# Hybrid trunk with routed experts: a flat run of comparisons, an earlier second gather, and another order inside a round

### Which function is being tuned?

```python
def moe_swiglu(h, w_router, b_router, w_gate, w_up, w_down):      # D = 1024, FFN_EXPERT = 3584
    t = h.reshape(B * S, D)
    probs = jax.nn.softmax(t @ w_router + b_router, axis=-1)
    top_p, top_i = lax.top_k(probs, 2)
    top_p = top_p / jnp.sum(top_p, axis=-1, keepdims=True)
    combine = jnp.sum(jax.nn.one_hot(top_i, 8) * top_p[..., None], axis=1)
    for e in range(8):
        y = y + combine[:, e:e + 1] * swiglu(t, w_gate[e], w_up[e], w_down[e])
```

### What was edited?

- Choices by count: each engine loads all the counts that it needs once, and for a choice it goes through one straight run of conditional branches, lowest width first; nested choices (many tokens or not, slim or not, width) share one run. The bodies come behind the run, and each ends with one jump to the common end. Before, the width was found by halving, with a load of the count at each level, and every level's end was passed on the way out. The choice between sets of large and of usual experts is now made for each set.
- The second set's gather and VectorE's writes of `xq` for it come in the first set's last steps (behind its last step and the down product two back). The turned outputs `yw` no longer share memory with `xq`.
- In a round the first narrow member comes first, then the wide one, then the others. The wait on the gathered rows (`group_x`) moves to the narrow step's `k` loop.
- A wide step does the gate products of all four tiles and then the up products; the gate's slot is freed after the first half.

```diff
-            for i in range(len(places)):
+            for i in [1, 0] + list(range(2, len(places))):
...
-        yw = xq.rearrange("p k s -> p (k s)")[:, 0:TT * D].rearrange("p (t d) -> p t d", t=TT)
+        yw = arena[:, 2048 + KT * 448:2048 + KT * 448 + TT * D].rearrange("p (t d) -> p t d", t=TT)
...
-        def by_width(eng, e, body, widths):
-
-            n = eng.value_load(counts[0:1, e:e + 1] if isinstance(e, int) else counts[0:1, bass.ds(e, 1)],
-                               min_val=0, max_val=S)
-
-            def choose(wider):
-                if len(wider) == 1:
-                    body(e, wider[0])
-                    return
-                half = len(wider) // 2
-                with eng.If(n > wider[half - 1]):
-                    choose(wider[half:])
-                    eng.nop()
-                with eng.Else():
-                    choose(wider[:half])
-                    eng.nop()
...
+        def loaded_counts(eng, places):
+
+            return {p: eng.value_load(counts[0:1, p:p + 1], min_val=0, max_val=S) for p in places}
+
+        def decide(eng, loaded, choice):
+
+
+            name = f"choice{choices.next()}"
+            start = nc.cur_bb
+            bodies = []
+
+            def compare(choice, label):
+                place, options = choice
+                later = []
+                for i, (w, chosen) in enumerate(options[:-1]):
+                    here = nc.cur_bb
+                    rest = f"{label}_over_{w}"
+                    eng.br_cond(loaded[place] > w, rest, f"{label}_{w}")
+                    (later if isinstance(chosen, tuple) else bodies).append((f"{label}_{w}", here, chosen))
+                    nc.switch_bb(rest, parent=here)
+                w, chosen = options[-1]
+                if isinstance(chosen, tuple):
+                    compare(chosen, f"{label}_{w}")
+                else:
+                    here = nc.cur_bb
+                    eng.br(f"{label}_{w}")
+                    bodies.append((f"{label}_{w}", here, chosen))
+                for target, here, chosen in later:
+                    nc.switch_bb(target, parent=here)
+                    compare(chosen, target)
+
+            compare(choice, name)
+            for target, here, body in bodies:
+                nc.switch_bb(target, parent=here)
+                body()
+                eng.br(f"{name}_end")
+            nc.switch_bb(f"{name}_end", parent=start)
...
-                def gather():
-                    pe.wait_ge(group_sel, g + 1)
+                def gather(of):
+                    pe.wait_ge(group_sel, of + 1)
+                    if of:
+                        pe.wait_ge(mulled, units[-1].fill + units[-1].fills)
+                    cols = HALF * (len(GROUPS[1]) - 1) + S if of else base + w
...
                 def step(s):
                     u = units[s]
-                    wg, wu = arrived(s, 0), arrived(s, 1)
...
                     if u.wide:
-                        for ft in range(STEP):
-                            if u.fill + ft >= UB:
-                                pe.wait_ge(mulled, u.fill + ft - UB + 1)
-                            for half, ws in enumerate((wg, wu)):
+                        for half in range(2):
+                            weights_in = arrived(s, half)
+                            for ft in range(STEP):
+                                if half == 0 and u.fill + ft >= UB:
+                                    pe.wait_ge(mulled, u.fill + ft - UB + 1)
                                 dst = ps[:, (u.fill + ft) % UB, half * S:half * S + w]
                                 for k in range(KT):
...
+                                if half:
+                                    ins.then_inc(filled, 1)
+                            owed[0] += 1
+                        return
...
-                gather()
+                if g == 0:
+                    gather(0)
                 for s in range(n + 2):
...
+                    if s == n and g == 0:
+                        gather(1)
                 turn_wide_output()
...
-            by_width(pe, 0, expert, WIDTHS)
-            by_width(pe, THIRD, lambda e, width: groups(width > HALF), [HALF, S])
+            loaded = loaded_counts(pe, [0, THIRD] + SLIM_PLACES + [places[0] for places in GROUPS])
+            decide(pe, loaded, (0, [(w, partial(expert, 0, w)) for w in WIDTHS]))
+            for g in range(2):
+                by_slim = (SLIM_PLACES[g], [(most, (GROUPS[g][0], [(w, partial(group, g, w, most == QUARTER)) for w in WIDE_WIDTHS]))
+                                            for most in (QUARTER, HALF)])
+                decide(pe, loaded, (THIRD, [(HALF, by_slim), (S, partial(any_group, g))]))
```

More of the change, by code:

```diff
@@ L16 @@
 from contextlib import ExitStack
+from functools import partial
 import concourse.bass as bass
@@ L120 @@
 SLIM_FROM = [2, 1]
+SLIM_PLACES = [places[first] for places, first in zip(GROUPS, SLIM_FROM)]
 Unit = namedtuple("Unit", "member round wide fill fills turn down downs")
@@ L819, in hidden @@
                             if ft == 0 and u.round:
-                                last = units[n // EJ * (u.round - 1)]
+                                last = [v for v in units if v.wide][u.round - 1]
                                 act.wait_ge(down_full, last.down + last.downs)
@@ L876, in any_group @@
                     ins.then_inc(any_copied, 1)
[L878 to L886, removed]
+            loaded = loaded_counts(act, [0, THIRD] + SLIM_PLACES)
+            decide(act, loaded, (0, [(w, partial(expert, 0, w)) for w in COARSE]))
+            for g in range(2):
+                by_slim = (SLIM_PLACES[g], [(QUARTER, partial(group, g, True)), (HALF, partial(group, g, False))])
+                decide(act, loaded, (THIRD, [(HALF, by_slim), (S, partial(any_group, g))]))
             act.wait_ge(moe_done, 1)
@@ L911, in step_count @@
             return ft_count(e, STEP * j + STEP - 1)
-        def by_width(eng, e, body, widths):
-            n = eng.value_load(counts[0:1, e:e + 1] if isinstance(e, int) else counts[0:1, bass.ds(e, 1)],
-                               min_val=0, max_val=S)
-            def choose(wider):
-                if len(wider) == 1:
-                    body(e, wider[0])
-                    return
-                half = len(wider) // 2
-                with eng.If(n > wider[half - 1]):
-                    choose(wider[half:])
-                    eng.nop()
-                with eng.Else():
-                    choose(wider[:half])
-                    eng.nop()
[L930 to L935, removed]
+        choices = Count()
@@ L1417, in free_owed @@
                         owed[0] = 0
-                def gather():
-                    pe.wait_ge(group_sel, g + 1)
+                def gather(of):
[3 more added lines that the diff above has]
+                    cols = HALF * (len(GROUPS[1]) - 1) + S if of else base + w
                     for k in range(KT):
                         if k >= UB:
-                            pe.wait_ge(group_x, KT * g + k - UB + 1)
+                            pe.wait_ge(group_x, KT * of + k - UB + 1)
                         for t in range(TT):
-                            ins = pe.matmul(ps[:, k % UB, 0:base + w], xn[:, t, k * P:(k + 1) * P], sel_g[:, t, 0:base + w],
+                            ins = pe.matmul(ps[:, k % UB, 0:cols], xn[:, t, k * P:(k + 1) * P], sel_g[:, t, 0:cols],
                                             start=(t == 0), stop=(t == TT - 1))
+                            if k == t == 0:
+                                free_owed(ins)
                         ins.then_inc(group_gathered, 1)
@@ L1448, in step, with gathered @@
                     u = units[s]
-                    wg, wu = arrived(s, 0), arrived(s, 1)
+                    def gathered(k):
+                        if s == 0:
+                            pe.wait_ge(group_x, KT * g + max(k, u.fill % UB + UB) + 1)
                     if u.wide:
-                        for ft in range(STEP):
-                            if u.fill + ft >= UB:
-                                pe.wait_ge(mulled, u.fill + ft - UB + 1)
-                            for half, ws in enumerate((wg, wu)):
+                        for half in range(2):
[3 more added lines that the diff above has]
+                                    pe.wait_ge(mulled, u.fill + ft - UB + 1)
@@ L1455, in step @@
                                 dst = ps[:, (u.fill + ft) % UB, half * S:half * S + w]
                                 for k in range(KT):
-                                    if s == ft == half == 0:
-                                        pe.wait_ge(group_x, KT * g + max(k, u.fill % UB + UB) + 1)
-                                    ins = pe.matmul(dst, ws[:, k, ft * P:(ft + 1) * P], xq[:, k, base:base + w],
+                                    ins = pe.matmul(dst, weights_in[:, k, ft * P:(ft + 1) * P], xq[:, k, base:base + w],
@@ L1460, in step @@
```

(41 more changed lines are left out.)

### What did one profiled run look like?

How to read it: one execution, slowest core, us unless ns; L and a number is a source line. 1 busy time by engine, 2 the same in 40 slices (tenths; PEclk the granted TensorE clock), 3 DMA queues, 4 the chain that set the end, 5 groups by cost and what they waited for, 6 DMA issues and landing times.

```text
span 1815.8 us, 21547 instructions
## 1 busy us (share of the span) xinstructions
PE 1528.8 (84%) x9442; PEld 1116.4 (61%) x9442; DVE 472.8 (26%) x1037; ACT 152.8 (8%) x380; POOL 33.4 (2%) x72
## 2 busy tenths in 40 slices
PE   4995799999798887958849989988988499888886
PEld 4854388864485664443218776775875288767774
DVE  1656235530257343040011111011001121111112
ACT  1005100000110210001000000000000000000000
POOL 1000000000002000000000000000000000000000
PEclk8996899999899898959969999899999799999998
DMA  9992229865241100807984999999999739999992
GB/s 341 387 392 75 93 108 356 288 264 212 93 142 45 47 1 0 291 35 270 404 301 169 391 394 378 369 395 375 368 394 380 282 143 394 393 394 393 394 395 115
DMA packets 205827, 483.79 MB, mean 266 GB/s; under 512 B 4225, under 2 KB 6682, under 8 KB 205698
## 3 DMA queue, kind: packets, MB, share of 16 engines
q1 hardware_dynamic: 205090, 481.46, 71.0%
q10 hardware_dynamic: 608, 0.47, 0.1%
HBM read 480.86 MB, written 1.05 MB: 265 GB/s over the span
## 4 chain that ended last, share of the span: by engine, by line
PE 67%; DMA 12%; issue 8%; DVE 7%; SPq 4%; ACT 1%; POOL 1%; DVEq 0%; ACTq 0%; POOLq 0%
PE ps L1043 17%; PE ps L1459 15%; DMA ring<-in_moe_w_gate 8%; PE ps L1030 8%; PE ps L1517 4%; PE ps L1470 3%; PE ps L1315 3%; PE ps L1482 3%; SPq L533 3%; DMA ring<-in_moe_w_down 2%; PE ps L1527 2%; PE ps L1075 2%; PE ps L1425 1%; DMA ring<-in_mod_w 1%; DMA ring<-in_attn_w_in 1%
## 5 line engine op out<-in xcount | busy, mean ns | idle before, releaser
L1043 PE MATMUL ps<-hT,ring 128*128 128x256 f32 x1472 | 329.5, 386 | 12.7 <-DVE hT L1781 9.3
L1459 PE MATMUL ps<-arena,ring 128*128 128x208 f32 (+1 forms) x1792 | 305.2, 334 | 38.0 <-issue 38.0
L1459 PEld LDWEIGHTS ps<-arena,ring 128*128 128x128 f32 x1792 | 301.6, 195 | 44.6 <-issue 43.5
L1043 PEld LDWEIGHTS ps<-hT,ring 128*128 128x128 f32 x1472 | 283.0, 193 | 55.8 <-DVE hT L1781 10.2
L1030 PE MATMUL ps<-ring,arena 128*128 128x512 f32 x368 | 159.4, 595 | 1.6 <-DVE arena L1910 1.6
L1517 PE MATMUL ps<-arena,ring 128*128 128x208 f32 (+1 forms) x896 | 149.3, 327 | 0.0
L1517 PEld LDWEIGHTS ps<-arena,ring 128*128 128x128 f32 x896 | 145.2, 190 | 0.9
L1470 PE MATMUL ps<-ring,arena 128*32 128x256 f32 x1792 | 115.1, 415 | 30.9 <-issue 30.9
L1030 PEld LDWEIGHTS ps<-ring,arena 128*128 128x128 f32 x368 | 70.5, 192 | 91.0 <-issue 89.0
L1470 PEld LDWEIGHTS ps<-ring,arena 128*32 128x32 f32 x1792 | 63.5, 119 | 78.8 <-issue 48.3
L1747 DVE SCALAR_TENSOR_TENSOR arena<-ring,cond,arena 128x512 f32<-128x512 f32 x140 | 105.3, 752 | 5.0
(11 more groups left out here) (315 smaller groups left out, 1080.5 us busy)
## 6 DMA issues: line engine op xcount, KB each, us to landing
ring<-in_moe_w_gate SPq DMA_DIRECT2D x56, 2048.0 KB, 19.4
ring<-in_moe_w_up SPq DMA_DIRECT2D x56, 2048.0 KB, 19.8
ring<-in_moe_w_down SPq DMA_DIRECT2D x56, 2048.0 KB, 19.6
ring<-in_mod_w SPq DMA_DIRECT2D x24, 2048.0 KB, 17.1
ring<-in_mlstm_w_in SPq DMA_DIRECT2D x8, 2048.0 KB, 8.6
ring<-in_attn_w_in SPq DMA_DIRECT2D x6, 2048.0 KB, 20.0
ring<-in_ffn_w_gate SPq DMA_DIRECT2D x5, 2048.0 KB, 13.1
ring<-in_ffn_w_up SPq DMA_DIRECT2D x5, 2048.0 KB, 12.2
```

What stands on the lines that cost most here:

```text
L1043: ins = pe.matmul(dst, w[:, k, c * P:(c + 1) * P], hT[:, k, :], start=(k == 0), stop=(k == KT - 1))
L1459: ins = pe.matmul(dst, ws[:, k, ft * P:(ft + 1) * P], xq[:, k, base:base + w], start=(k == 0), stop=(k == KT - 1))
```

### How fast was the old version?

| | |
|---|---|
| median of 3 runs | 1819.04 us (1817.61 to 1819.21) |
| the profiled execution, its own time | 1817.54 us |
| its span in the profile | 1815.8 us |
| TensorE busy, weight loads busy | 1528.8 us (84%), 1116.4 us (61%) |
| VectorE, ScalarE, GpSimd busy | 472.8, 152.8, 33.4 us |
| mean granted TensorE clock | 0.918 |
| moved by DMA | 483.79 MB, 266 GB/s on the mean |
| first set, first gather to last spread | 941.29 to 1422.28 us |
| second set, the same | 1449.42 to 1802.72 us |
| DMA share in 940-960 and 960-980 us | 0.17, 0.07 |
| DMA share in 1440-1450, 1450-1460, 1460-1470, 1470-1480 us | 0.11, 0.01, 0.01, 0.01 |

### What happened to the run time?

The kernel now needs 3.2% less time.

The changed kernel takes 1760.66 us (median of 4 runs, 1758.56 to 1761.66) against 1818.98 us before: ratio 0.968, 95% interval 0.967 to 0.970, that is 58 us faster. The forecast was 1756 us, range 1738 to 1782.

The account below looks back on a forecast made before the run. The prediction took the weight stream as the expert stage's bound. Gains at the two sets' starts, 33.5 + 38 (capped from 44), less 8 for new stops, made 63 us: 1819 - 63 = 1756 us, 8 in 10 between 1738 and 1782.

Parts of the forecast that it names:

- The stalls at the choices: At each set's start, TensorE's 26 us "issue" piece, read as far jumps, falls to about 8 us: 18 us less.
- both dearer outcomes: At the choices: every comparison costs its own jump, 1779 us; or each waits for its own code block, 1825 us.
- new short stops: After the narrow step, wide gate tiles come right behind it: some 8 us taken off the gain.
- The second gather moves into time in which TensorE waits for weights anyway: 11 us less: Second set's start: the gather, 11.16 us before, goes into TensorE's waiting time, 11 us less.
- A narrow member first takes about 7 us ... for 22.5: First step at each set's start: 7 and 4 us for 22.5 and 19.1, so 15.5 and 15 less.
- The cap: Second set's start: the 44 us gain is limited to 38 us, about as long as the stream stood still.
- The stream as the bound: Expert stage: the weight stream bounds it (share 1.04, 393 GB/s); time is won only where it stands still.

### Why the total was right and half of its terms were wrong

The forecast was 63 us faster, and 58 us came. Two parts of the change bring them: the straight run of comparisons (36.7 us put in alone) and the wide step that does all gate products and then all up products (22.4 us lost when it alone is undone). The gather and the order of the members bring nothing in the changed kernel.

**The stalls at the choices: right, and the main cause.** The prediction took 18 us off the stall at either set, by reading the 26 us as far jumps paid with code fetches. With only the run of comparisons put into the kernel before, the stalls fell from 26.35 to 10.16 us and from 27.14 to 6.93 us and the time from 1816.77 to 1780.07 us. That is 36.7 us of 58. The prediction left about 8 us at either set; 10.28 and 6.78 us were left in the changed kernel. The other way round, nested choices put back into the changed kernel cost 28.6 us; the second stall came back there only as 22.26 us.

That the cost is fetched code and not comparing is borne out by two measurements. Within the first stall the instruction queue moved 7 blocks of 16 KB with nested choices and 3 with the run, 3.8 and 3.4 us of stall for each, and in all nine kernels the stall ends 2.5 to 4.3 us after its last block has started. And with each comparison made three times the second stall grew by only 0.41 us for 6 more comparisons, the first by 6.36 us for 10 more, together with a fourth block. So both dearer outcomes that the prediction named fall: neither a jump nor a block is paid for each comparison. The straight run also does away with the load of the count at each level and with the way out past every level's end; no run separates these from the jumps. The queue's rows don't say which engine a block was for, so the price of one block is an estimate. The Trainium skill, "Runtime: NRT & Kernel Launch", section "Instruction fetch mechanics", says that code comes in blocks of 16 KiB and that a taken branch to code outside the present window must wait for a fetch; the trace agrees in the block's size (0.11 MB / 7) and in the direction, and the page gives no price for such a wait.

**Gate then up in a wide step: missed as a gain, about 20 us.** The prediction put it down only as a source of "new short stops". In the kernel before, a wide step did the gate and the up product of a tile together, tile by tile. Put back alone, this costs 22.4 us (1760.66 to 1783.09); put back in the kernel with the wide member first it costs 17.6 us (1759.52 to 1777.13). The kernels of a pair did not run side by side; by their ratios to the kernel before it is 25 and 20 us. What it does is seen in a round of the kernel before. TensorE waited for gate and up together and held both slots to the end of the step (start us, us, instruction, idle before):

```profile
1271.55 25.64 PE L1459 MATMUL ps<-arena,ring 128*128 128x208 f32 x128 [7.47 <-issue]
```

SyncE issued its last possible load at 1278.61 us and had no free slot until 1297.43 us:

```profile
1278.61 2.45 SPq L530 DMA_DIRECT2D ring<-in_moe_w_gate  x1
1297.43 0.37 SPq L530 DMA_DIRECT2D ring<-in_moe_w_up  x1
```

The stream ran dry before that, from about 1295 us on:

```profile
1295.00:1300.00 5.00, 5.00 (x51) 3.35 (x51) 0.84 (x2) 0.55 (x2) 0.00 (x0) 1.00 0.50 140
```

With the gate's slot freed half way through the step, the issues of the changed kernel follow one another through the same part of a round, and the stretch from 1030 to 1350 us has a share of 1.04 where it had 1.01:

```profile
1276.78 5.31 SPq L535 DMA_DIRECT2D ring<-in_moe_w_down  x1
1282.27 2.44 SPq L532 DMA_DIRECT2D ring<-in_moe_w_gate  x1
1284.80 7.54 SPq L532 DMA_DIRECT2D ring<-in_moe_w_up  x1
1292.53 6.04 SPq L535 DMA_DIRECT2D ring<-in_moe_w_down  x1
```

About 10 us of standstill between rounds (time in which the weight stream is missing) vanish in every kernel with this step and come back in every one without it. The rest of its gain lies at the sets' starts (36.1 us of standstill there tile by tile, 27.8 us in the changed kernel). The new step differs in a second way: it begins when its gate weights are there, where the old one waited for both. No run separates the earlier start from the earlier freeing. The prediction read the middle of a set from one stretch of the second set, at 1.04, and took it for all: the standstills between the rounds of the first set, 9.9 us, were in the same trace.

**"The second gather moves into time in which TensorE waits for weights anyway: 11 us less": wrong, 3 us at most.** With the gather put back behind the choice the kernel took 1757.04 us, not slower than the changed one at 1760.66. The step that failed is how long TensorE waits. In the kernel before, the wait ahead of the first set's last down product, the place to which the gather was moved, is 3.20 us long:

```profile
1403.90 3.51 PE L1527 MATMUL ps<-ring,arena 128*32 128x256 f32 x32 [3.20 <-DMA ring<-in_moe_w_down]
```

A gather of 10.5 us can't be hidden in it. In the changed kernel even this wait is gone: the stream is ahead there, and the chain from 1355.5 to 1403.9 us has no transfer in it. The gather was moved from one place on TensorE's critical path to another, and the early one works on 384 columns where the late one needs 304. With only the straight run put into the kernel before, the wait is there too (3.19 us). With the wide member first and tile by tile steps, the changed kernel is that kernel with the early gather added, and took 1777.13 us against 1780.07 us without it: 2.9 us less, as much as the wait, at the edge of the noise (ratio 0.979 against 0.980, overlapping intervals).

**"A narrow member first takes about 7 us ... for 22.5": wrong, 0.** The 15.5 us at the first set and 15 us at the second compare only the time to the first free slot. With the wide member first again the changed kernel took 1759.52 us, the same; tile by tile the wide member first was even 6 us faster (1777.13 against 1783.09 us). Two slots freed early feed the stream for some 10 us, and then it stands while the wide step runs: tile by tile and narrow first, the DMA share is 0.72 in 940 to 960 us and 0.49 in 960 to 980 us. The standstill is cut in two, not removed, since the same work on TensorE still stands ahead of it. When gate-then-up frees a slot in the middle of the step, even the first slot comes only some 4 us later with the wide member first (half of its step from 939.96 us on is over at 951 us; the narrow step ends at 947 us).

So the sum was nearly right by an error that made up for another: beside the 36 us for the stalls it credited the gather and the order with 35.5 us, and took 8 us off for new short stops. These 27.5 us, which the runs put at 0 or a little below, stand where gate-then-up brings about 20. That the total came out within 5 us is luck in this half. The cap also counts: the second set's standstill was 40.3 us, not 38.

**The stream as the bound: right.** The time went down by 58.3 us and the standstill of the stream by 57.9 us, and the median less the sum of standstills is between 1728.6 and 1736.0 us for all nine kernels.

Not settled: where in the code the blocks' borders lie (no run moved the code), which part of the nested form's stall is far jumps and which the repeated loads of the count, and whether the earlier gather is a loss of 3.6 us in the changed kernel or none.

### What carries over to other kernels?

In these runs a choice on the chip cost by the blocks of code that were fetched for it, not by its comparisons: load all the counts first, compare in one compact run, and jump once; here that was 36.7 us for two choices. Where a ring of buffers feeds the bottleneck, look for consumers that hold several slots through a long step, and let them give each back as soon as it is read. Before crediting a reordering, ask whether it removes work ahead of the stall or only moves it: two such moves here were worth 3 us at most. And before hiding work in a wait, read how long that wait is: 10.5 us of gather met one of 3.2 us.

### What did the runs show of the hardware beyond what was expected?

While the weights kept the DMA engines full, a stall at a choice lasted 3.4 to 4.2 us for each block of 16 KB that the instruction queue moved in it (10.28 us with 3, 26.35 with 7, 16.64 with 4 and comparisons made three times). The blocks come in a row, not at once. Those of the nested choices come in pairs: at the second set of the kernel before, the pairs start at 1424.80, 1432.43 and 1440.01 us, 7.6 us apart, while the stream runs, and the next one at 1444.93, 4.9 us later, when it stands. With nested choices put back into the changed kernel, where the stream was standing for most of the second stall, the steps are 4.9, 4.7 and 5.8 us, and the stall is 22.26 us with 8 blocks, as many as go with the 27.14 us of the kernel before. For the straight run the state of the stream made no difference: the second stall is 6.78 us in the changed kernel, where the stream was running dry (112 GB/s), and 6.78 us with the gather put back, where it ran at 387 GB/s.

The work right after a stall ran at a low granted clock. In the changed kernel TensorE did nothing for 6.78 us, and from 1410.72 to 1415 us the clock was at the lower of its two levels (0.50; 0.72 on the mean of 1410 to 1420 us, 1.00 in the next 10 us). The same 64 matmuls took 6.02 us there and 3.59 us behind a gather.
